# Values turned by transposes and subtracted on the vector engine, in the chain of a gated DeltaNet

### What is the reference?

```python
w, u = solved from T = I + strict(beta * k k^T * decay)    # T^-1 applied to beta*k*exp(gc) and beta*v
def step(S, xs):
    q_c, qk_c, u_c, w_c, k_c, gl_c = xs
    v_new = u_c - w_c @ S
    o = q_c @ S + qk_c @ v_new
    S = S * exp(gl_c) + k_c^T @ v_new
    return S, o
```

### What does the change do?

The values are turned by `transpose` with the identity into banks 4 and 5, at the same two places in TensorE's program where they were multiplied by minus the identity. ScalarE copies the turned values into R, one group before and one between its two copies of Z. TensorE's product of scaled keys and state starts a new accumulation in the same banks, after ScalarE has read them, and the vector engine then writes R as the product less the copy, after UI and ahead of the second spare piece. Two semaphores are new (`vt_made`, `vt_read`); three chains of the later stage now count on one semaphore.

```diff
@@ -630,7 +630,7 @@
 
 
         names = ("g_exp g_incl g_masked kk_made nt_made inv_self inv_turned eg_made ke_made lu_cut "
-                 "kt_made kdec_made mt_made mt_read y_made y_read z_made z_read ui_made ui_read r_made r_read vn_made vn_read "
+                 "kt_made kdec_made mt_made mt_read y_made y_read z_made z_read ui_made ui_read vt_made vt_read r_made r_read vn_made vn_read "
                  "su_made s_made sg_made sbr_made si_made sf_made qk_made qk_read qd_made o_made o_added").split()
         s_ = {x: sem("s_" + x) for x in names}
         prep_loaded, nt_stored, gi_stored = [sem(f"prep_loaded{i}") for i in range(2)], [sem(f"nt_stored{i}") for i in range(2)], sem("gi_stored")
@@ -858,7 +858,12 @@
 
             need(pe, s_["s_made"], 2 * nst(n))
             need(pe, s_["r_read"], 2 * n)
-            values = lambda g: [pe.matmul(out(4, h), vv[r][:, hs(h)], cst(K_NEG), start=h == 4 * g, stop=False) for h in grp(g)]
+
+            def values(g):
+                for h in grp(g):
+                    mm = pe.transpose(out(4, h), vv[r][:, hs(h)], ident)
+                mm.then_inc(s_["vt_made"], 1)
+
             if full:
                 for g in range(2):
                     pe.wait_ge(s_["mt_read"], f + g + 1)
@@ -885,8 +890,9 @@
             pe.wait_ge(s_["ke_made"], n + 1)
             wait_state(pe, n)
             for g in range(2):
+                pe.wait_ge(s_["vt_read"], 2 * n + g + 1)
                 for h in grp(g):
-                    mm = pe.matmul(out(4, h), ke[r][:, hs(h)], state_in(u)[:, hs(h)], start=False, stop=h == 4 * g + 3)
+                    mm = pe.matmul(out(4, h), ke[r][:, hs(h)], state_in(u)[:, hs(h)], start=True, stop=True)
                 mm.then_inc(s_["r_made"], 1)
             if u in QCOL:
                 pe.wait_ge(s_["kdec_made"], 2 * nst(n + 1))
@@ -936,13 +942,13 @@
                     for h in range(4 * g, 4 * g + 4):
                         ins = act.activation(KDEC[:, hs(h)], ps[:, 2 * HALF + h * P:2 * HALF + (h + 1) * P], ACT.Copy, scale=colu("kdec", u, h))
                     ins.then_inc(s_["kdec_made"], 1)
-            if full:
-                for g in range(2):
+            for g in range(2):
+                act.wait_ge(s_["vt_made"], 2 * n + g + 1)
+                need(act, s_["vn_made"], 2 * n)
+                act.activation(R[:, gs(g)], bank(4 + g), ACT.Copy).then_inc(s_["vt_read"], 1)
+                if full:
                     act.wait_ge(s_["z_made"], f + g + 1)
                     act.activation(Z[:, gs(g)], bank(2 + g), ACT.Copy).then_inc(s_["z_read"], 1)
-            for g in range(2):
-                act.wait_ge(s_["r_made"], 2 * n + g + 1)
-                act.activation(R[:, gs(g)], bank(4 + g), ACT.Copy).then_inc(s_["r_read"], 1)
             if n < INV_UNITS:
                 for g in range(2):
                     act.wait_ge(s_["vn_made"], 2 * n + g + 1)
@@ -972,6 +978,9 @@
                     dve.wait_ge(s_["ui_made"], f + g + 1)
                     dve.wait_ge(s_["y_read"], f + g + 1)
                     dve.tensor_tensor(UI[:, gs(g)], Y[:, gs(g)], bank(6 + g), ALU.add).then_inc(s_["ui_read"], 1)
+            for g in range(2):
+                dve.wait_ge(s_["r_made"], 2 * n + g + 1)
+                dve.tensor_tensor(R[:, gs(g)], bank(4 + g), R[:, gs(g)], ALU.subtract).then_inc(s_["r_read"], 1)
             spare(n, 1)
             if u in QCOL:
                 for g in range(2):
@@ -1023,9 +1032,9 @@
         gu_loaded = [sem(f"gu_loaded{i}") for i in range(NGU)]
         dn_loaded = [sem(f"dn_loaded{i}") for i in range(NDN)]
         gu_used, dn_used, h_added = sem("gu_used"), sem("dn_used"), sem("h_added")
-        m_sq, m_sum, m_ln, m_rs, m_t, m_done = (sem("m_" + x) for x in ("squares", "summed", "sums_read", "rstd", "self", "done"))
+        m_sq, m_sum, m_ln, m_rs, m_done = (sem("m_" + x) for x in ("squares", "summed", "sums_read", "rstd", "done"))
         f_gate, f_pad, f_conv, f_silu, f_hid, f_self = (sem("f_" + x) for x in ("gate", "padded", "convolved", "silu", "hidden", "self"))
-        pl_self, pl_d = sem("pl_self"), sem("pl_pooled")
+        pl_d = sem("pl_pooled")
         out_stored = sem("out_stored")
         o_made2, pl_made = sem("o_projected"), sem("pl_made")
 
@@ -1440,7 +1449,7 @@
             for m in range(KT):
                 dve.wait_ge(o_made2, m + 1)
                 dve.scalar_tensor_tensor(h_v[:, m, :], bank(4 + m % 2, WN), ml(0, 2, m), x_v[:, m, :], ALU.mult, ALU.add).then_inc(h_added, 1)
-            fchain, pchain, nchain = Chain(dve, f_self), Chain(dve, pl_self), Chain(dve, m_t)
+            fchain = pchain = nchain = Chain(dve, f_self)
             wnorm_dve(dve, 0, nchain)
             ffn_dve(dve, 0, fchain)
             wnorm_dve(dve, 1, nchain)
```

### Where does the old version spend its time?

One profiled execution on the slowest core, in us unless ns is written; L12 is line 12 of the kernel. 1 busy time (PEld: TensorE's weight loads), 2 busy tenths in 40 slices (PEclk: granted clock), 3 DMA queues, 4 the chain that ended last, 5 costly groups with the idle time before them and its releaser, 6 DMA issues.

```text
span 1234.9 us, 16584 instructions; the slowest of 8 cores (1200.8 to 1234.9 us)
## 1 busy us (share of the span) xinstructions
PE 972.5 (79%) x6274; PEld 898.7 (73%) x6274; DVE 750.1 (61%) x1864; ACT 405.9 (33%) x734; POOL 210.3 (17%) x134
## 2 busy tenths in 40 slices
PE   1927798999977684575578788977777999949998
PEld 0315796889867674475578788877767999949998
DVE  3375899999859977693497577865542232063320
ACT  1355135657534333224233343431132111022110
POOL 0051101012024323512121323332200000000000
PEclk9966898888878896787788899998888999979999
DMA  9804325443258587868632887775559772946834
GB/s 292 273 1 134 122 72 157 130 141 113 62 144 191 146 244 202 255 196 221 143 102 84 240 269 237 229 251 178 193 159 368 261 271 75 352 187 232 293 107 154
DMA packets 143990, 231.05 MB, mean 187 GB/s; under 512 B 51567, under 2 KB 99815, under 8 KB 141863
## 3 DMA queue, kind: packets, MB, share of 16 engines
q1 hardware_dynamic: 141607, 221.60, 57.7%
q10 hardware_dynamic: 2304, 8.39, 2.2%
HBM read 204.57 MB, written 25.39 MB: 186 GB/s over the span
## 4 chain that ended last, share of the span: by engine, by line
PE 44%; DVE 22%; DMA 12%; issue 8%; SPq 7%; ACT 4%; POOL 2%; DVEq 0%; ACTq 0%; POOLq 0%
PE ps L473 8%; PE ps L1088 7%; PE ps L1092 7%; PE ps L1101 7%; DVE acc L547 5%; DMA astc<-ada_t_in 4%; DMA adac<-ada_c_in 3%; DVE acc L545 2%; SPq L775 2%; PE ps L480 2%; PE ps L1515 2%; DVE astg L370 1%; SPq L671 1%; PE ps L875 1%; PE ps L904 1%
## 5 line engine op out<-in xcount | busy, mean ns | idle before, releaser
L473 PE MATMUL ps<-pxh,wh 128*128 128x446 f32 (+1 forms) x408 | 172.3, 422 | 30.3 <-DVE pxl L1382 30.3
L547 DVE SCALAR_TENSOR_TENSOR acc<-pad,small,acc 128x132 f32<-128x132 f32 (+2 forms) x576 | 193.6, 408 | 2.0
L473 PE MATMUL ps<-pxl,wh 128*128 128x446 f32 (+1 forms) x408 | 159.0, 390 | 0.0
L473 PE MATMUL ps<-pxh,wl 128*128 128x446 f32 (+1 forms) x408 | 158.9, 389 | 0.0
L473 PEld LDWEIGHTS ps<-pxh,wh 128*128 128x128 f32 x408 | 85.6, 210 | 45.1 <-issue 26.6
L1088 PE MATMUL ps<-wide,wgu 128*128 128x148 f32 (+1 forms) x704 | 94.8, 290 | 12.7 <-DVE wide L1072 12.7
L1088 PEld LDWEIGHTS ps<-wide,wgu 128*128 128x128 f32 x704 | 90.3, 197 | 13.1 <-DVE wide L1072 13.1
L718 PE MATMUL ps<-k 128*128 128x128 f32 x240 | 43.8, 357 | 71.0 <-DVE nt L708 51.9
L359 POOL TENSOR_TENSOR wl<-wraw,wh 128x1024 fp32r<-128x1024 f32 x17 | 45.2, 2658 | 312.2 <-ACT wh L355 245.0
L718 PEld LDWEIGHTS ps<-k 128*128 128x128 f32 x240 | 41.2, 265 | 74.1 <-issue 53.7
L473 PEld LDWEIGHTS ps<-pxl,wh 128*128 128x128 f32 x408 | 85.7, 210 | 10.5 <-issue 5.7
(11 more groups left out here) (229 smaller groups left out, 1756.3 us busy)
## 6 DMA issues: line engine op xcount, KB each, us to landing
wgu<-w_units_in SPq DMA_DIRECT2D x49, 1024.0 KB, 6.1
astc<-ada_t_in SPq DMA_DIRECT2D x48, 512.0 KB, 8.1
wdn<-w_down_in SPq DMA_DIRECT2D x16, 1408.0 KB, 11.2
astg<-ada_t_in SPq DMA_DIRECT2D x32, 512.0 KB, 5.8
k<-k_scratch SPq DMA_DIRECT2D x30, 512.0 KB, 6.3
wraw<-w_units_in SPq DMA_DIRECT2D x17, 512.0 KB, 8.0
wqb<-w_units_in ACTq DMA_DIRECT2D x16, 512.0 KB, 6.4
gcr<-gc_scratch SPq DMA_DIRECT2D x15, 512.0 KB, 10.6
```

The costliest lines, as they stand in the source:

```text
L473: mm = pe.matmul(out, wt[v % 2][:, k * P:(k + 1) * P], x, start=k == 0 and n == 0, stop=k == KT - 1 and n == 2)
L547: ins = dve.scalar_tensor_tensor(a[:, o:o + w], p_[:, o + j:o + j + w], wt, a[:, o:o + w], ALU.mult, ALU.add)
```

### How long did it take before?

| | before |
|---|---|
| time, median of 3 | 1220.16 us |
| profiled execution: time of its slowest core (span) | 1234.9 us |
| spans of the eight cores in it | 1200.8 to 1234.9 us |
| PE busy | 972.5 us, 79% |
| DVE busy | 750.1 us, 61% |
| ACT busy | 405.9 us, 33% |
| POOL busy | 210.3 us, 17% |
| R copies on ScalarE in the chain (30) | 17.9 us, 597 ns each |
| value products on TensorE in the chain (237 records) | 34.3 us |

### Did it help?

The kernel now needs 1.0% more time.

The changed kernel took 1235.86 us (median of 8 runs), the kernel before 1222.98 us (median of 8). The ratio is 1.0105, 95% interval 1.0067 to 1.0142: slower by about 1%. Executions in which one die ran at a lower clock are in these medians and are left out of every ratio here.

A forecast was written before the change was run, and what follows sets the result against it. The chain of fifteen units, about 630 to 905 us, was taken to bound the end, in slots through the vector engine and its loads. Added 9, 4 and 2 us, less 3 and 1, gave +11 us: 1231 us, range 1220 to 1243.

The forecast's parts named there:

- R's step: Vector engine, between UI and the reduction ahead of VN: two subtractions of 512 columns from PSUM, 1.28 us, 1.20 on the chain.
- The step that failed: Slot units: chain runs through vector engine and a DMA wait; R's subtractions push VN back 1.2 us, about 1.3 us a slot.
- an earlier exponential and key scaling on the freed ScalarE: ScalarE, freed of two R copies of 0.60 us: earlier exponential and key scaling, perhaps 1 us gained.
- the way to the other side: Slots: freed ScalarE and shorter product release loads earlier; DMA waits of 7 to 10 us shrink over 1.2 us, end near 1214.
- the seven slots: Slot units, bound through the vector engine and its loads: seven times 1.3 us, 9 us added.
- the four window units: Window units of the chain: about 1 us each, 4 us added.
- the early units: Early units, where the vector engine also has the inversion: 2 us added.
- 3 and 1 for TensorE and ScalarE: Savings subtracted: TensorE's kept 0.2 us in each of 15 units, 3 us; earlier exponential and key scaling on ScalarE, perhaps 1 us.

### Why was the prediction right, and where its sum was not?

**The outcome and its main cause.** A slowdown of about 0.9% was forecast (1231 us, 11 us more), and a ratio of 1.0105 was measured, some 13 us. The main cause is the one named, that R's step moved from ScalarE to the vector engine. With that step alone moved, values still multiplied and summed in PSUM and no transposes at all, the kernel was slower by 1.8% (interval 1.0% to 2.5%) and its chain 12.2 us longer in the profile (315.7 to 327.9 us). With the transposes alone, the ratio was 0.9993. But the way in which the move costs time is another than the one forecast, and that the sum came out is in good part luck.

**The step's size.** R's step was put at 1.28 us for two groups, 1.20 us on the path, read off UI, which is the same form. Measured: 0.69 us for one group where each waits for TensorE, and 1.28 us for two back to back. A plain copy of the summed R takes the same 1.28 us, so the second operand costs nothing. The Trainium skill, page "VectorE: DVE Perf Modes", section "Why PSUM operands drop a tier", says that an operand in PSUM caps fp32 at the basic rate; the equal durations agree.

**The step that failed: what the slots wait for.** The forecast had each slot wait for the weights' loads as before, with R's 1.2 us added behind that wait, ahead of VN. After the change most slots don't wait that way. On the chains that ended last, between 690 and 800 us, loads took 16 to 56 us on each core before, and none on four of the eight cores after. The serial row of computation from one state to the next had become longer than the loads. The shortest slots show it, as nothing but this row bounds them: 17.32 us before, 18.90 after. This is what the 48 slots numbered 2 to 7 of each kernel show (eight cores, six slots; "stretch" is what the reductions of the modulation weights took above 1.22 us each, per core; "key scaling" is when GpSimd's multiplication of keys and exponentials began, median, from VN's start):

| kernel | shortest, us | mean, us | stretch, us | key scaling, us |
|---|---|---|---|---|
| before | 17.32 | 18.65 | 0.5 | +0.8 |
| the values' transposes alone | 16.86 | 18.43 | 0.2 | +1.4 |
| before, with idle subtractions behind UI | 17.52 | 18.51 | 0.0 | +0.7 |
| before, R copied by the vector engine | 18.10 | 19.96 | 4.3 | -4.1 |
| changed | 18.90 | 20.23 | 4.2 | -3.4 |
| changed, full products for transposes | 19.35 | 19.90 | 4.6 | -3.4 |
| changed, transposes issued twice | 19.33 | 19.74 | 4.2 | -3.4 |
| changed, reduction behind VN | 17.90 | 19.47 | 1.3 | -2.1 |

R's step itself adds 0.78 us to the row (17.32 to 18.10 us with the step alone moved), not 1.2 or 1.3. That much the loads' wait can hide: in the kernel with that step alone moved, the 31 slots in which no reduction was stretched took 18.41 us on average, against 18.50 us in 46 slots before.

**What lengthened the slots, first: the key scaling met a reduction.** The forecast counted an earlier exponential and key scaling on the freed ScalarE as a gain of 1 us. It did come earlier, and it cost time. Before, GpSimd's key scaling (2.36 us) ran after VN had begun; without R's copies on ScalarE it began 3.4 us ahead of VN, and the reduction between R and VN fell into it and took 1.92 us in place of 1.22. That is 0.70 us on the row, and 47 of 48 slots had it in some measure, 0.18 to 0.71 us. With R copied by the vector engine and no transposes, 17 of 48 slots had a reduction of 3.05 to 3.42 us and took 22.80 us on average. In the three kernels in which ScalarE kept R's copies, the reductions stayed at 1.2 us in nearly every slot. That the key scaling is the cause of the longer reductions is shown by their times (last section). That it would be worth this much to hold it back is an estimate: no run delayed it alone.

**Second: the clock.** The sum had no clock. In the slots TensorE is done 0.45 us sooner ahead of its wait for Y, and so waits longer: 2.12 or 2.13 us in all 48 slot groups between 680 and 830 us, where before it had mostly waited 1.67 us and never over 1.97. The products from MT and Y then often run at a granted clock near 0.5, 1.2 GHz: 3.64 us in place of 2.05, and the slot takes 20.5 us in place of 18.90. In the 48 slots of the table the product took over 3 us 34 times, against 3 times before, and that makes 1.1 us a slot on average. With full products in place of the transposes, or with each transpose issued twice, no group was slow. A slot then took 19.4 and 19.3 us (20.5 in the changed kernel), of which 0.45 us are TensorE's longer work, and the time was no better than the changed kernel's by more than these runs resolve: about 1228.7 us against 1213.73 to 1222.23 for the kernel before in the first case, ratio 1.0123 in the second. So the clock is a cost of the changed kernel, but the slowdown doesn't need it.

**Together.** Over the six slots, the products from MT and Y account for 6.4 us more per core (six times 3.21 less 2.15 us) and the stretched reductions for 3.7 (4.2 less 0.5). The slots grew by 9.5 us (111.9 to 121.4). This is an estimate from durations, as a part of each can fall into waits, but it leaves little for R's step, which had been given all of it.

The Trainium skill, page "TensorE: Matmul & The Clock Gate", section "Part 4: PE-mode transpose", says that transposes don't count as busy in the way that products do, and don't bring the clock up. By that, the doubled transposes should have left the clock as low as single ones; they left no slow group in 56, as full products did (0 of 56). Here the measurement decides against that reading.

**A term that absorbed.** The forecast held the loads' waits fixed in its sum and named their shrinking as the way to the other side. They did shrink: the vector engine's wait for modulation weights in the slots fell from 25.6 to 13.7 us on average of the cores. It wasn't enough to turn the sign, as the row of computation had become the longer of the two, but it hid a part of the new work.

**The terms by stage.** Forecast for the seven slots: 9 us; measured 11.0 (137.5 to 148.5). For the four window units: 4; measured 2.5. For the early units: 2; measured 0.3. Less 3 and 1 for TensorE and ScalarE; the transposes alone shortened the profiled chain by 3.8 us, but the timed runs don't resolve it. The slots cost more and the rest less than said, and the total fits. That fit is luck: R's step was counted at more than it adds, the clock and the stretched reductions were not counted, and the shrinking waits were held at nothing.

**What stays open.** Two idle subtractions a unit behind UI, in ten of the fifteen units, left the slots as they were and yet cost 0.5% of the time (ratio 1.0051); where that arises isn't seen in the profile. R's step with a plain copy cost more (1.8%) than the whole change (1.05%), and the intervals overlap, so which of the two kernels is slower isn't shown. No run kept R on the vector engine with the key scaling where it had been, so the shares of the two aren't separated by a time. With R's step alone moved the context units also took 2.9 us longer (96.4 against 93.5), and why isn't shown.

### What carries over to other kernels?

When a step moves from one engine to another, look at both. On the engine that gets it, ask what waits for the result: 0.78 us of new serial work was nearly hidden while the slots still waited for loads. On the engine that loses it, ask what now comes earlier and which instructions that will run beside: here it was GpSimd's key scaling, which lengthened reductions from 1.22 to between 1.9 and 3.4 us. The place in the engine's order matters as well: moving one reduction from before VN to behind it gave back 0.8 us a slot. And halving TensorE's work on the values, in a stage that TensorE mostly doesn't bound, brought nothing that the time resolves (ratio 0.9993).

### What was not expected of the hardware?

**A vector-engine reduction waits for GpSimd's multiplication.** Between 670 and 830 us of all cores in the eight kernels, 1567 reductions (128x1024, both operands in SBUF) ran with none of GpSimd's multiplications (128x1024, also in SBUF) beside them, and the longest took 1.23 us. Another 192 were already running when such a multiplication began, and also took at most 1.23 us; the key scaling, 2.36 us otherwise, often took 2.8 us then. But 268 began while a multiplication still had more than 0.15 us to run, and all but one of these took what it had left plus 1.08 us, to within 0.02 us. So a reduction waited out a multiplication that had begun before it. R's subtraction, which has an operand in PSUM, was not held up: one that began 0.01 us behind the key scaling took its usual 0.69 us (at 767.88 us).

**The clock fell on a small difference.** 0.45 us less work, and a wait of 2.12 to 2.13 us in place of 1.67 to 1.97, turned 3 slow groups of 59 into 34 of 56. All that were slow, before too, came behind a wait of 1.96 us or more. The wait alone doesn't decide it: in the changed kernel one group ran at 2.05 us after 2.12 us idle and the next at 3.64 us after 2.13; with the transposes alone 10 of 46 groups behind waits of over 1.9 us were slow, and with the reduction moved behind VN 15 of 50. In the changed kernel's 34 slots in which the product took over 3 us the unit took 20.5 us each time, and in nine of the ten in which it took 2.05 us, 18.9 us; before, it varied from 17.3 to 22.4 us.
